# Attention weighted sums as plain fp32 matmuls instead of two fp32r passes over split halves

## The edit

The turned probabilities are copied once by VectorE into `p_t` (fp32), and the turned values once by ScalarE into `v_rows` (fp32). The weighted sum of a pair is one plain fp32 matmul a chunk of 128 keys, with 64 stationary columns and 256 moving ones, in place of two fp32r matmuls with 128 stationary columns. ScalarE's `probs_high`, VectorE's `probs_low`, `values_low` and `add_halves` go; one copy by ScalarE brings the result to `o_t`.

```diff
-        v_split = m.sbuf("v_split", [P, 2, 3, N_KV_HEADS, 2, HD], F32R)
+        v_rows = m.sbuf("v_rows", [P, 2, 3, N_KV_HEADS, HD])
-        p_hi = m.sbuf("p_hi", [P, 2, 3, 2, P], F32R)
-        p_lo = m.sbuf("p_lo", [P, 2, 3, 2, P], F32R)
+        p_t = m.sbuf("p_t", [P, 2, 3, 2, P])
-        weighted = m.psum("weighted", [P, 2, P])
+        weighted = m.psum("weighted", [HD, 2, P])
...
                 def weigh(pair):
                     tile, half, _ = tile_and_heads(pair)
-                    pe.wait_ge(p_lo_made, 2 * pair + 2)
+                    pe.wait_ge(p_copied, 2 * pair + 2)
...
-                        pe.wait_ge(pair_added, pair)
+                        pe.wait_ge(pair_copied, pair)
                     out = weighted[:, :, :tile.rows]
                     for c, w in tile.chunks:
-                        v = v_split[:w, tile.slot, c, half].rearrange("p a d -> p (a d)")
-                        pe.matmul(out, v, p_lo[:w, pair % 2, c, :, :tile.rows], start=(c == 0), stop=False)
-                        last = pe.matmul(out, v, p_hi[:w, pair % 2, c, :, :tile.rows], start=False,
-                                         stop=(c == len(tile.chunks) - 1))
+                        last = pe.matmul(out, v_rows[:w, tile.slot, c, half], p_t[:w, pair % 2, c, :, :tile.rows],
+                                         start=(c == 0), stop=(c == len(tile.chunks) - 1))
...
-                def probs_low(tile, h):
+                def copy_probs(tile, h):
                     n = N_HEADS * tile.t + h
-                    dve.wait_ge(p_hi_made, n + 1)
                     s = n // 2 % 2
...
+                    dve.wait_ge(probs_turned, n + 1)
+                    if n >= 4:
+
+                        dve.wait_ge(pair_done, n // 2 - 1)
+                    by_chunk(dve.tensor_copy, tile, tile.rows, p_t[:, s, :, h % 2], turned[:, h % 2]).then_inc(p_copied, 1)
...
-                def values_low(tile):
...
-                def add_halves(pair):
...
-                def values_high(tile):
+                def copy_values(tile):
...
-                def probs_high(tile, h):
...
-                def copy_half(pair):
...
+                def copy_pair(pair):
+                    tile, half, j = tile_and_heads(pair)
                     act.wait_ge(pair_done, pair + 1)
-                    if pair >= 2:
-
-                        act.wait_ge(pair_added, pair - 1)
-                    plain_copy(other_half[here, pair % 2, :, :tile.rows], weighted[there, :, :tile.rows]
-                               ).then_inc(half_copied, 1)
+                    if tile.t >= 2 and pair % HALF_HEADS == 0:
+
+                        act.wait_ge(o_stored[tile.slot], 32 * tile.round_)
+                    plain_copy(o_t[HD * half:HD * (half + 1), tile.slot, j:j + 2, :tile.rows], weighted[:, :, :tile.rows]
+                               ).then_inc(pair_copied, 1)
```

More of the change, by code:

```diff
@@ L624, in attention_and_fourier @@
         inv_t = m.sbuf("inv_t", [N_HEADS, P])
-        other_half = m.sbuf("other_half", [P, 2, 2, P])
         o_t = m.sbuf("o_t", [P, 2, HALF_HEADS, P])
@@ L657, in attention_and_fourier @@
         v_turned = m.sem("v_turned")
-        v_hi_made = m.sem("v_hi_made")
-        v_lo_made = m.sem("v_lo_made")
+        v_copied = m.sem("v_copied")
         scored = m.sem("scored")
@@ L663, in attention_and_fourier @@
         probs_turned = m.sem("probs_turned")
-        p_hi_made = m.sem("p_hi_made")
-        p_lo_made = m.sem("p_lo_made")
+        p_copied = m.sem("p_copied")
         pair_done = m.sem("pair_done")
-        half_copied = m.sem("half_copied")
-        pair_added = m.sem("pair_added")
+        pair_copied = m.sem("pair_copied")
         sink_shifted = m.sem("sink_shifted")
@@ L856, in scale @@
                     r, s, t = tile.rows, tile.slot, tile.t
-                    pool.wait_ge(pair_added, HALF_HEADS * (t + 1))
+                    pool.wait_ge(pair_copied, HALF_HEADS * (t + 1))
                     pool.wait_ge(inv_loaded, 32 * (t + 1))
@@ L904, in turn_values @@
                     if tile.t >= 1:
-                        pe.wait_ge(v_lo_made, tile.t)
+                        pe.wait_ge(v_copied, tile.t)
                     if tile.t >= 2:
@@ L916, in turn @@
                     if n >= 2:
-                        pe.wait_ge(p_lo_made, n - 1)
+                        pe.wait_ge(p_copied, n - 1)
                     for c, w in tile.chunks:
@@ L926, in weigh @@
                     tile, half, _ = tile_and_heads(pair)
-                    pe.wait_ge(p_lo_made, 2 * pair + 2)
+                    pe.wait_ge(p_copied, 2 * pair + 2)
                     if pair % HALF_HEADS == 0:
-                        pe.wait_ge(v_lo_made, tile.t + 1)
+                        pe.wait_ge(v_copied, tile.t + 1)
                     if pair >= 1:
-                        pe.wait_ge(pair_added, pair)
+                        pe.wait_ge(pair_copied, pair)
                     out = weighted[:, :, :tile.rows]
                     for c, w in tile.chunks:
-                        v = v_split[:w, tile.slot, c, half].rearrange("p a d -> p (a d)")
-                        pe.matmul(out, v, p_lo[:w, pair % 2, c, :, :tile.rows], start=(c == 0), stop=False)
-                        last = pe.matmul(out, v, p_hi[:w, pair % 2, c, :, :tile.rows], start=False,
-                                         stop=(c == len(tile.chunks) - 1))
+                        last = pe.matmul(out, v_rows[:w, tile.slot, c, half], p_t[:w, pair % 2, c, :, :tile.rows],
+                                         start=(c == 0), stop=(c == len(tile.chunks) - 1))
                     last.then_inc(pair_done, 1)
@@ L942, in turn_inverse @@
                     pe.wait_ge(inv_ready, tile.t + 1)
-                    pe.wait_ge(v_lo_made, min(tile.t + 2, N_TILES))
+                    pe.wait_ge(v_copied, min(tile.t + 2, N_TILES))
                     pe.transpose(turned_vi[:N_HEADS, 3, :tile.rows], inv_denom[:tile.rows, tile.slot, :],
@@ L1105, in _ @@
                     if head_at(n - LOW_LAG):
-                        probs_low(*head_at(n - LOW_LAG))
+                        copy_probs(*head_at(n - LOW_LAG))
                     if head_at(n):
@@ L1110, in _ @@
                         query_low(tile_at(n, -4))
-                    if tile_at(n, -1):
-                        values_low(tile_at(n, -1))
                     if tile_at(n, 8):
@@ L1116, in _ @@
                         invert(tile_at(n, 10))
-                    if pair_ending(n - ADD_LAG) is not None:
-                        add_halves(pair_ending(n - ADD_LAG))
                     for i in fold_units_of(n):
@@ L1160, in values_high @@
                         act.wait_ge(pair_done, HALF_HEADS * (tile.t - 1))
-                    by_chunk(plain_copy, tile, HD, v_split[:, tile.slot, :, :, 0],
-                             turned_vi[:].rearrange("p c (g d) -> p c g d", g=N_KV_HEADS)).then_inc(v_hi_made, 1)
-                def probs_high(tile, h):
[L1165 to L1171, removed]
-                def copy_half(pair):
-                    tile, half, _ = tile_and_heads(pair)
-                    here, there = slice(HD * half, HD * (half + 1)), slice(HD * (1 - half), HD * (2 - half))
+                    by_chunk(plain_copy, tile, HD, v_rows[:, tile.slot],
+                             turned_vi[:].rearrange("p c (g d) -> p c g d", g=N_KV_HEADS)).then_inc(v_copied, 1)
+                def copy_pair(pair):
+                    tile, half, j = tile_and_heads(pair)
                     act.wait_ge(pair_done, pair + 1)
-                    if pair >= 2:
-                        act.wait_ge(pair_added, pair - 1)
-                    plain_copy(other_half[here, pair % 2, :, :tile.rows], weighted[there, :, :tile.rows]
-                               ).then_inc(half_copied, 1)
+                    if tile.t >= 2 and pair % HALF_HEADS == 0:
+                        act.wait_ge(o_stored[tile.slot], 32 * tile.round_)
+                    plain_copy(o_t[HD * half:HD * (half + 1), tile.slot, j:j + 2, :tile.rows], weighted[:, :, :tile.rows]
+                               ).then_inc(pair_copied, 1)
                 def sink_terms(tile):
@@ L1227, in _ @@
                     if pair_ending(n - ADD_LAG) is not None:
-                        copy_half(pair_ending(n - ADD_LAG))
+                        copy_pair(pair_ending(n - ADD_LAG))
                     if tile_at(n, -5):
@@ L1233, in _ @@
                     if tile_at(n, -2):
-                        values_high(tile_at(n, -2))
+                        copy_values(tile_at(n, -2))
                     if tile_at(n, 9):
@@ L1246, in _ @@
                             copy_cos(u)
-                    if head_at(n - TURN_LAG):
-                        probs_high(*head_at(n - TURN_LAG))
         m.clear_semaphores()
```

## The program it belongs to

```
scores = einsum('bnqkgd,bnskd->bnkgqs', qb, kwin) * (HEAD_DIM ** -0.5)
logits = where(mask, scores + bias, NEG_INF)
m = maximum(max(logits, axis=-1), sink_l)
p = exp(logits - m[..., None])
denom = sum(p, axis=-1) + exp(sink_l - m)
o = einsum('bnkgqs,bnskd->bnqkgd', p, vwin)
o = o / transpose(denom, (0, 1, 4, 2, 3))[..., None]
```

## Baseline

| what | value |
|---|---|
| median of 3 runs | 3387.8 us (3385.18 to 3390.5) |
| the profiled execution's own time | 3392.33 us |
| its span in the trace | 3390.6 us |
| TensorE matmul busy, share of the span | 3086.6 us, 91% |
| VectorE busy | 1712.6 us, 51% |
| ScalarE busy | 1363.0 us, 40% |
| first and last weighted-sum matmul start at | 685.7 us, 936.2 us |
| mean granted TensorE clock of the execution | 0.956 of full speed |

### Its profile

The page is one execution under the profiler, slowest core; times in us unless marked ns, Lnnn a source line. Parts: engine busy times, 40 slices in busy tenths (PEclk is TensorE's granted clock), DMA queues, the critical chain, the costliest instruction groups (busy, mean ns, idle before and its releaser), DMA issues. The chain is left out here.

```text
span 3390.6 us, 60112 instructions
## 1 busy us (share of the span) xinstructions
PE 3086.6 (91%) x24116; PEld 3007.8 (89%) x24116; DVE 1712.6 (51%) x3152; ACT 1363.0 (40%) x2323; POOL 722.0 (21%) x498
## 2 busy tenths in 40 slices
PE   7999999798859999839999999999999999999970
PEld 6999999788848888729999999999999999999970
DVE  6222000188845665455555565555555555555537
ACT  6311111288843434204444444444444444444422
POOL 1456400044303221310101111011101110011216
PEclk9999999899979999959999999999999999999995
DMA  4333322356463334225656666666666666666635
GB/s 135 115 127 130 124 67 63 123 142 174 113 194 105 120 108 133 83 82 161 194 192 201 187 186 195 194 197 184 198 195 192 182 189 199 201 184 189 193 90 213
DMA packets 497704, 530.24 MB, mean 156 GB/s; under 512 B 77224, under 2 KB 462136, under 8 KB 494032
## 3 DMA queue, kind: packets, MB, share of 16 engines
q1 hardware_dynamic: 413504, 433.01, 41.4%
q0 software_dynamic: 81680, 85.77, 9.7%
q10 hardware_dynamic: 2304, 8.39, 0.6%
HBM read 440.10 MB, written 86.66 MB: 155 GB/s over the span
## 5 line engine op out<-in xcount | busy, mean ns | idle before, releaser
L2154 DVE TENSOR_TENSOR moe_w_lo<-moe_stage,moe_w_hi 128x2048 fp32r<-128x2048 f32 (+1 forms) x320 | 651.3, 2075 | 332.8 <-ACT moe_w_hi L2097 332.1
L2005 PE MATMUL moe_sums<-moe_x_lo,moe_w_hi 128*128 128x258 f32 x3072 | 755.2, 284 | 0.9 <-DVE moe_x_lo L2170 0.9
L2006 PE MATMUL moe_sums<-moe_x_hi,moe_w_hi 128*128 128x258 f32 x3072 | 751.0, 282 | 0.0
L2005 PEld LDWEIGHTS moe_sums<-moe_x_lo,moe_w_hi 128*128 128x128 f32 x3072 | 582.4, 190 | 1.2 <-DVE moe_x_lo L2170 1.2
L2006 PEld LDWEIGHTS moe_sums<-moe_x_hi,moe_w_hi 128*128 128x128 f32 x3072 | 581.5, 189 | 0.0
L2097 ACT ACTIVATE moe_w_hi<-moe_stage 128x2048 fp32r<-128x2048 f32 (+1 forms) x320 | 539.1, 1732 | 21.6 <-DMA moe_stage<-in_w_e_down 13.8
L2010 PE MATMUL moe_sums<-moe_x_hi,moe_w_lo 128*128 128x258 f32 x3072 | 431.3, 283 | 0.0
L100 PE MATMUL inp_proj<-inp_h_hi,inp_w_lo 128*128 128x344 f32 x1248 | 401.7, 322 | 5.1 <-DVE inp_w_lo L425 2.8
L101 PE MATMUL inp_proj<-inp_h_lo,inp_w_hi 128*128 128x344 f32 x1248 | 401.3, 322 | 0.0
L102 PE MATMUL inp_proj<-inp_h_hi,inp_w_hi 128*128 128x344 f32 x1248 | 400.3, 321 | 0.0
L2010 PEld LDWEIGHTS moe_sums<-moe_x_hi,moe_w_lo 128*128 128x128 f32 x3072 | 393.6, 189 | 0.0
(11 more groups left out here) (232 smaller groups left out, 5388.5 us busy)
## 6 DMA issues: line engine op xcount, KB each, us to landing
moe_stage<-in_w_e_gate SPq DMA_DIRECT2D x96, 1024.0 KB, 5.1
moe_stage<-in_w_e_up SPq DMA_DIRECT2D x96, 1024.0 KB, 7.0
moe_stage<-in_w_e_down SPq DMA_DIRECT2D x128, 768.0 KB, 9.4
mrg_gate<-u_t SPq DMA_DIRECT2D x56, 256.0 KB, 3.2
inp_w_stage<-in_w_in SPq DMA_DIRECT2D x26, 512.0 KB, 6.0
u_t<-inp_u_out SPq DMA_DIRECT2D x11, 1032.0 KB, 5.0
u_t<-inp_early SPq DMA_DIRECT2D x11, 1032.0 KB, 4.7
inp_early<-in_x SPq DMA_DIRECT2D x16, 512.0 KB, 3.4
```

The source lines that it names most:

```text
L2005: pe.matmul(out, w, x_lo[:, k, :], start=first and n == 0, stop=False)
L2006: pe.matmul(out, w, x_hi[:, k, :], start=False, stop=False)
L2154: dve.tensor_tensor(w_lo[:, s, :w], stage[:, s, :w], w_hi[:, s, :w].bitcast(F32), ALU.subtract).then_inc(w_lo_made, 1)
```

## Forecast, written ahead of the run

Before the change no engine alone set the pace; after it TensorE was to be the limit. 37 us of added matmul time less 30 us recovered was put at 3393 us, range 3375 to 3410 us.

## Measured

New time over old: 1.0066, so slower.

The changed kernel takes 3411.18 us (median of 4 runs, 3409.44 to 3414.21) against 3388.18 us for the kernel before (4 runs): a ratio of 1.0066, 95% interval 1.0051 to 1.0081, so 0.66% or 23 us slower. The profiled execution took 3409.44 us, its span is 3407.8 us.

A forecast was written before the change was run, and what follows sets the result against it.

The forecast's parts named there:

- the price: Weighted sums on TensorE: six fp32r matmuls 0.80 us, plain fp32 1.38 us, so 0.58 us more a pair, 37 us for 64 pairs.
- TensorE becomes the limit, almost without a pause: Steady attention stretch: VectorE and ScalarE get about a quarter free, and TensorE's 25.6 us of idle time mostly closes.
- what comes back: Steady attention stretch: relieving ScalarE and VectorE of split and additions closes TensorE's waits, an estimated 30 us recovered.
- the strongest way to a slower end: Lags between engines keep TensorE waiting, little of its 25.6 us idle returns, about 3412 us; slower by over 0.2% had 0.40.
- The sum: Whole kernel: 37 us added less 30 us recovered, under 7 us either way of nothing, written as 3393 us.

## Afterwards

### Why the prediction was wrong

The change made the kernel 23 us (0.66%) slower. The main cause is the price of plain fp32 matmuls: the weighted sum of a pair of heads took TensorE 0.71 us as six fp32r matmuls and takes 1.64 us as three plain fp32 ones, 57 us over the attention stage, and in the changed stage TensorE is the limit (idle 2.7 of 235 us, before 25.6). With the operands in fp32r (so that their low parts are lost) and nothing else altered, three matmuls a pair, the kernel took 3373.1 us, 38 us less; with every plain fp32 matmul issued twice it took 3490.3 us, 79 us more.

**Failed: the price.** The prediction said 0.80 us for the six fp32r matmuls, 1.38 us for plain fp32, 0.58 us a pair and 37 us in all. This term was mis-sized, 20 us too low, at both ends:

- The six cost 0.71 us. The pair that I read stands directly behind a turn of the probabilities, and there the first two starts are 0.20 us apart in place of 0.12, whatever matmul comes (the Fourier matmuls too). I counted these 0.08 us in.
- The plain fp32 group costs 1.64 us. The streaming was right within 7%: 0.215 us a record, two records a matmul, where 0.23 was taken from 128-column matmuls. Missing was 0.35 us a pair of pauses: where a group stands between fp32r matmuls, 0.09 us ahead of it, 0.15 us from its first start to the next matmul's (1.44 against 1.29) and 0.11 us until the start after that. A row of back-to-back fp32 records, as the one of eight that I read, doesn't show what entering and leaving such a group costs. Twelve fp32r matmuls a pair in its place, 1.40 us and so 0.11 us more than the streaming of the six records but no pauses, took a ratio of 1.0012 to the kernel before against 1.0066: 18 us less.

The Trainium skill, "FP8 and Floating Point Precision", section "TensorE Precision Notes", says that true fp32 goes through the array in four passes. By that and the 2.4 GHz of this stretch (granted clock 1.00) I estimate 0.427 us for 256 columns. The traces agree: one such matmul more costs 0.43 us.

**Right: TensorE becomes the limit, almost without a pause.** The waits for the low parts and for the addition of the halves, 11.1 and 8.3 us, are gone, and TensorE's idle time in 235 us of the stage fell from 25.6 to 2.7 us.

**Right in size, only half right in its reason: what comes back.** 30 us were forecast; 57 us of work came and 23 us of time, so 34 came back. The prediction gave the relief of ScalarE and VectorE as the reason. With six fp32r matmuls a pair, TensorE's work as before, the relieved arrangement took a ratio of 0.9958: the relief is worth 14 us. The rest is absorption that a fuller TensorE brings in either arrangement: the kernel before with twelve matmuls a pair in place of six got 43 us of work and took only 17 us more. In the trace of the changed kernel TensorE's idle time in 235 us of the stage is 23 us less than before, and the granted clock there rose from 0.97 to 1.00, worth up to 7 us: together 30 of the 34. I had named as the strongest way to a slower end (3412 us) that the lags keep TensorE waiting. The time came out there, but not for that reason: they do not, and that the two times nearly agree is coincidence.

**The sum and the range.** The sum was 37 - 30, which on 3388 us gives 3395 us and not the 3393 that was written; no figure stands for the 2 us. The range ended at 3410 us, 1 us short. With the measured price in the prediction's own sum, 57 - 30, it would have been 3415 us.

So the account by the ratios is: minus 14 us for the work taken off ScalarE and VectorE, plus 37 us for plain fp32 in place of six fp32r matmuls (57 us of work, 20 of them absorbed), in all plus 23. Not settled is what the pauses at a plain fp32 group are. A group that stands directly behind the turn of the probabilities costs 1.64 us like one between fp32r matmuls, and with every group put there the ratio was 1.0056. But a turn, though its operands are fp32, is a transpose with one record and not a plain fp32 matmul with two, so a change between the two forms is not ruled out as their cause.

### What to carry to other kernels

Where TensorE shares the limit, compare exact forms by the columns that they stream: a split whose high and low halves lie side by side in the 128 stationary columns streams the moving operand twice (0.24 us for 256 columns and 128 keys here), plain fp32 four times (0.43 us and the pauses), though it needs half the instructions and no split. Price a matmul form from the next start after a whole group, on both sides, and from a group that waited for nothing. Time added to an engine that is 90% busy in a ring of three is absorbed in part (here 26 of 43 us in the kernel before, and 25 of 43 in the changed one from six to twelve fp32r matmuls a pair) and, once the engine is full, costs one for one (79 us of streaming added to the changed kernel took 79 us), so find out on which side of that point the change ends.

### What the runs showed of the hardware

- A group of six records of plain fp32 matmuls costs 0.35 us beyond its streaming (1.64 against 6 times 0.215 us), once a group: with twelve records the group costs 2.93 us, 0.35 beyond 12 times 0.215. This did not depend on whether an fp32r matmul or a transpose of fp32 stood ahead of it.
- A transpose of a 128x128 fp32 block leaves one record, where a plain fp32 matmul leaves two.
- In these kernels a TensorE that waited more also had a lower granted clock. From 700 to 910 us it was idle for 28.0 us at a clock of 0.95 with three fp32r matmuls a pair, 22.2 us at 0.98 in the kernel before, and 2.7 us at 1.00 in the changed kernel. In the form with three fp32r matmuls, behind the wait of 3.42 us that ends at 796.53 us, TensorE's starts are twice as far apart, 0.22 in place of 0.12 us for 260 columns (1.2 in place of 2.4 GHz), for about 5 us. By windows of 5 us the granted clock there is 1.00, then 0.51 and 0.80 (the number behind the five busy times):

```profile
790.00:795.00 5.00, 3.11 (x24) 2.59 (x22) 3.05 (x14) 1.09 (x3) 1.82 (x4) 1.00 1.08 273
795.00:800.00 5.00, 3.47 (x15) 3.50 (x16) 3.02 (x6) 4.60 (x11) 1.82 (x1) 0.51 0.49 156
800.00:805.00 5.00, 5.00 (x34) 4.90 (x34) 3.42 (x14) 2.27 (x6) 1.29 (x1) 0.80 0.89 194
```

  The Trainium skill, "TensorE: Matmul & The Clock Gate", Part 1, says that across three measured kernels the gate passed 4 or 8 of every 8 pulses and no number between. The starts here agree: in a row of 260-column matmuls they are 0.21 to 0.22 us apart from 797.84 to 801.92 us, then once 0.16, then 0.12, and the 0.51 and 0.80 are means over windows that hold both rates.
